# Reordering a gated DeltaNet phase: a weight split, the value taps, the norms and two block copies change places

## The chip, the cores and the metric

The kernel runs on one core of a Trainium2 chip. The metric is device time in microseconds (us) of one launch. TensorE is called PE, VectorE DVE, ScalarE ACT, GpSimd POOL, SyncE SP; SP issues the loads and stores of this phase.

## The reference

One layer of a hybrid streaming encoder for a prompt of 1024 rows and a sample of 32 rows, width 1024, all in fp32: an input LayerNorm with modulation; mixer A (gated DeltaNet, 8 heads of 128); mixer B (chunk-band softmax attention, 8 heads of 64); a gated merge; LayerNorm; a hierarchical mixture of 16 experts; LayerNorm. The change touches mixer A alone, which computes for each head:

```python
c_out, new_conv = causal_conv(u, conv_state, conv_w)      # 4 taps, on q, k and v
act = jax.nn.silu(c_out)
q = l2norm(act[..., :QK_A]) * (DKA ** -0.5);  k = l2norm(...);  v = act[..., 2 * QK_A:]
beta = sigmoid(b_raw);  g = -exp(a_log) * softplus(a_raw + dt_bias)
# in chunks, with G = cumsum(g), decay_in = exp(G_i - G_j) for i >= j:
M = where(strict, beta_i * (k k^T) * decay_in, 0)
u_v, w_k = triangular_solve(M + eye, [beta * v, beta * exp(G) * k])
qk = (q k^T) * decay_in
# scan over the chunks:
u = u_v - w_k S;   o = (q exp(G)) S + qk u;   S = S * g_last + k_dec^T u
o = o * rsqrt(mean(o * o) + eps) * norm_w * silu(z)
```

## The kernel before

The launch is a chain of phases: entry (LayerNorm, modulation), DeltaNet (mixer A), attention, merge, residual, dispatch, experts. Each engine has a program of its own, written out by hand, and the programs meet in semaphores. Within an engine the order is the order of the code: an instruction that waits holds back all that is behind it.

In phase_deltanet the 1056 rows stand in 9 tiles of 128 (the last holds the sample's 32). A pass of the outer loop, h from -1 to 7, does three things at once:

- **The recurrence of head h**, one tile (SLOTS = 9) after the other. In slot n PE multiplies WE by the state S (L1004, L1007), DVE forms u (L1275), PE multiplies by kd and PT (L1013, L1014), DVE updates S (L1279), ACT copies the output from PSUM (obuf, L770).
- **The preparation of head a = h + 1**, as generators named prep on PE, ACT and DVE. Each `yield` ends a piece; PE and ACT take one piece per slot, DVE two. Then come the stages of A2, in this order: QK, BT, B, B2, W, TT, T_O, Q, T_V, TX, WK, UV. A stage is a set of small matmuls in three PSUM groups (stg[0..2]); full[g] tells that a group is written and free[g] that ACT or DVE has evacuated it. The triangular inverse goes through BT, B, B2, W and TT, each of which needs the evacuated result of the one before.
- **The projections of later heads** (fill = products), 3 x 8 steps of 3 matmuls of 352 columns per weight block, spread between the other matmuls by slot_steps and stage_steps: mostly 6 steps per slot and 3 or 4 per stage. Results lie in two PSUM banks, which ACT empties (take).

Names that the argument needs:

- A weight block of 128 x 1024 is loaded by SP into the single buffer wraw (L574). ACT rounds it to w_high (high, L625), then DVE or POOL forms w_low = wraw - w_high (low, L1065 and L813). SP may load block w + 1 when w_low of block w is made (weights_split in weights). PE's first matmul of a block waits for the same semaphore. There are two pairs w_high and w_low and one wraw. DVE makes w_low of the blocks in by_vector: one in the slots, one behind a stage named in after_stage with the number 2, one with the number 3.
- On ACT, high(w) stands behind the third take of a block, so in head 0 to 5 one high stands behind stage BT's fill and ahead of the evacuation of stage B (evacuate_halves, L723, tile B, shown as WE).
- V taps: the convolution of v for head a is one ACT instruction (tap 0) and three on DVE (L1033, f<-raw,cw,f), each behind a stage. Then ACT applies silu (L666, L667) and PE transposes it in T_V.
- norms: PE sums the squared q over the columns (L908) into group 1 (stage SQ) after ACT's square (L672); DVE's L1130 (qe) reads it. Group 1 was last used by T_ET, which DVE empties with nine instructions, three per group (off_diagonal, L1058, tile N).
- RT and R: the diagonal blocks of the inverse, copied by ACT (L707, L711) after DVE's last transposes (x_done, L1137). Stage BT waits for RT, stage TT for R.
- yat (L1195) is the square of obuf; its sum, ssq, leads to the output's norm (L1197 to L1203).

Of the kernel before, what the change touches and what calls it, by code (L numbers as in the profile page):

```python
# [397 lines left out]
def phase_deltanet(nc, c):  # L398
# [16 lines left out]
    QB, KB, VB, ZB = range(4)  # L415
# [12 lines left out]
    EARLY = 2  # L428

    in_slots = [first_job[h] + 1 for h in range(-1, HA - 1)]  # L430
    after_stage = {"QK": 2, "W": 3}
    by_vector = sorted(in_slots + [first_job[h] + n for h in range(-1, HA - 1) for n in after_stage.values()
                                   if first_job[h] + n < first_job[h + 1] + (n == 2)])
    by_pool = [w for w in range(EARLY, NEXT + 1) if w not in by_vector]
# [29 lines left out]
    for h in range(-1, HA):  # L464
        a = h + 1
# [9 lines left out]
    with ExitStack() as ctx:  # L475
        def buf(name, shape):
            return sb(nc, ctx, name, shape)
# [8 lines left out]
        Dm, EG, ET, N, TT, kt, kd, PT, UV = (buf(n, [P, PAD]) for n in  # L486
                                             ("Dm", "EG", "ET", "N", "TT", "kt", "kd", "PT", "UV"))
# [4 lines left out]
        B, B2 = we[:, 0:TILES * HB2], we[:, PAD:PAD + TILES * HB2]  # L492
# [60 lines left out]
        def evacuated(eng, a, stage):  # L553
            for g in range(NGRP):
                eng.wait_ge(free[g], use[a, stage, g] + 1)
# [7 lines left out]
        with nc.Block() as block:  # L563
# [53 lines left out]
            def _(act):  # L617
# [56 lines left out]
                def prep(a):  # L674
                    if a > 0:
                        tap(a, QB)
                    yield
                    silu(a, KB)
                    yield
                    act.wait_ge(s["dm_min"], a + 1)  # L680
                    act.activation(Dm[:, :], Dm[:, :], ACT.Exp).then_inc(s["dm"], 1)
                    yield
                    if a > 0:
                        act.wait_ge(s["r"], a)
                    evacuated(act, a, "KK")
                    for r in range(RPB):
                        x = act.activation(blk[r * BS:(r + 1) * BS, 0:TILES, :],
                                           by_tile(ET)[r * BS:(r + 1) * BS, :, r * BS:(r + 1) * BS], ACT.Copy)
                    x.then_inc(s["blk_in"], 1)
                    yield  # L690
                    silu(a, QB)
                    square(a)
                    yield
                    act.wait_ge(s["cols"], a + 1)
                    act.activation(col[:, 1, :], col[:, 0, :], ACT.Sqrt).then_inc(s["rk"], 1)
                    if a > 0:
                        tap(a, VB)
                    yield
                    yield
                    yield  # L700
                    for g in range(NGRP):
                        src = take_from(act, a, "T_K", g)
                        act.activation(grp(kt, g), src[:, 0:W3], ACT.Copy).then_inc(free[g], 1)
                    yield
                    act.wait_ge(s["x_done"], a + 1)
                    for r in range(RPB):
                        x = act.activation(hby(RT)[r * BS:(r + 1) * BS, :, r % 2 * BS:(r % 2 + 1) * BS],  # L707
                                           blkT[r * BS:(r + 1) * BS, :, :], ACT.Copy)
                    x.then_inc(s["rt"], 1)
                    for r in range(RPB):  # L710
                        x = act.activation(hby(R)[r * BS:(r + 1) * BS, :, r % 2 * BS:(r % 2 + 1) * BS],  # L711
                                           blk[r * BS:(r + 1) * BS, 0:TILES, :], ACT.Copy)
                    x.then_inc(s["r"], 1)
# [46 lines left out]
                for h in range(-1, HA):  # L760
                    a, done = h + 1, 0
                    part = prep(a) if a < HA else iter(())
                    for n in range(SLOTS):
                        next(part, None)
                        if h >= 0:
                            r = rows_of(n)
                            if n == 0 and h > 0:
                                act.wait_ge(full[NGRP - 1], use[h - 1, "T_O", NGRP - 1] + 1)
                            act.wait_ge(s["o"], NCHUNK * h + n + 1)
                            act.activation(obuf[0:r, n, :], ob[(NCHUNK * h + n) % 2][0:r, 0:P], ACT.Copy).then_inc(s["o_taken"], 1)  # L770
                        now = done + sum(slot_steps(h, n))
                        for i in range(subs_done(h, done), subs_done(h, now)):
                            take(i)
                        done = now
                    for _ in part:
                        pass
                    for i, stage in enumerate(A2):
                        if a < HA:
                            if stage == "B":
                                evacuate_halves(a, "B", B)  # L780
                            if stage == "TT":
                                evacuate_corners(a)
                            if stage == "T_O":
                                silu(a, VB)
                            if stage == "Q":
                                evacuate_upper(a, "Q", lambda g: hgrp(Q, g)[HALVES[0], :].rearrange("p (t n) -> p t n", n=HB2))
                            if stage == "TX":
                                evacuate_upper(a, "TX", lambda g: grp3(TT, g)[HALVES[0], :, HB2:P])
                            if stage == "WK":
                                for g in range(NGRP):  # L790
                                    src = take_from(act, a, "WK", g)
                                    act.activation(WE[:, G3 * g:G3 * g + G3, 0:P], src[:, 0:W3].rearrange("p (t n) -> p t n", n=P),
                                                   ACT.Copy).then_inc(free[g], 1)
                            if stage == "UV":
                                evacuate(a, "UV", UV)
                            if stage == "Q" and a + 1 < HA:
                                tap(a + 1, KB)
                        if h >= 0 and stage == "B2":
                            act.wait_ge(s["ms"], h + 1)
                            act.activation(ssq[:, 2, :], ssq[:, 1, :], ACT.Sqrt).then_inc(s["rms"], 1)  # L800
                        now = done + stage_steps(h, i)
                        for k in range(subs_done(h, done), subs_done(h, now)):
                            take(k)
                        done = now
# [33 lines left out]
            def _(pe):  # L838
# [63 lines left out]
                def norms(a):  # L902

                    pe.wait_ge(s["sq"], a + 1)
                    pe.wait_ge(free[1], use[a, "SQ", 1])
                    for t in range(TILES):
                        for rows in HALVES:
                            mm = pe.matmul(stg[1][rows, t:t + 1], tl(sqq, t)[:, rows], c.consts[:, C_ONE, 0:1], start=True, stop=True)  # L908
                    mm.then_inc(full[1], 1)

                def prep(a):
                    yield
                    pe.wait_ge(s["actv"], 3 * a + 1)
                    stage(a, "KK", mul(f[KB], f[KB]))
                    yield
                    yield
                    evacuated(pe, a, "KK")
                    stage(a, "T_ET", turn(ET))
                    yield
                    yield  # L920
                    yield
                    norms(a)
                    yield
                    stage(a, "T_K", turn(f[KB]))
                    yield
# [61 lines left out]
                for h in range(-1, HA):  # L987
                    a = h + 1
# [35 lines left out]
            def _(dve):  # L1024
# [48 lines left out]
                def prep(a):  # L1073
# [51 lines left out]
                    dve.wait_ge(s["x_one"], a + 1)  # L1125
                    for j in range(1, HALF - 1):
                        eliminate(j)
                        if j == 8:
                            src = take_from(dve, a, "SQ", 1)
                            dve.tensor_scalar(qe[:, a % 2, :], src[:, 0:TILES], float(P * RMS_EPS), float(P * RMS_EPS * L2_EPS),  # L1130
                                              ALU.mult, ALU.add).then_inc(free[1], 1)
                        if j in (4, 7, 10):
                            yield
# [16 lines left out]
                def second(h, a, name):  # L1150
                    if a < HA:
# [16 lines left out]
                            combine_halves(a, "W", A1T, A1T, ALU.add)  # L1168
                        if name == "QK":
                            combine(a, "QK", PT, Dm, ALU.mult)  # L1170
                        if name in ("BT", "B", "TT"):
                            tap(a, VB, 1 + ("BT", "B", "TT").index(name))
                        if name == "B":
                            evacuated(dve, a, "T_K")
                            if a > 0:
# [85 lines left out]
                for h in range(-1, HA):  # L1261
                    a = h + 1
# [1538 lines left out]
```

## Time and profile before

| | us |
|---|---|
| median of 3 runs (lowest, highest) | 1872.63 (1868.97, 1874.63) |
| profiled execution, its time | 1868.97 |
| its span, first to last instruction | 1867.0 |
| PE busy in the span | 1691.3 (91%) |
| DVE busy | 1082.6 (58%) |
| ACT busy | 759.2 (41%) |
| POOL busy | 149.1 (8%) |

The profile is one execution. Busy time says how long an engine had an instruction in work; it says nothing of which engine waits for which. Spans of PE are modelled with pipelined ends, so two matmuls of 0.32 us can start 0.16 us apart. A row of a timeline has the start, the time, the engine, the line, the operation and its tiles; in square brackets stands how long the engine was idle before it and which instruction released it.

### The profile page before, as it was taken

The page shows a single profiled execution, that of the slowest core. Times are in us where ns is not written, and L with a number is a line of the kernel's source. Part 1 is how long each engine was busy: PE and PEld are TensorE (multiplying, and loading weights), DVE is VectorE, ACT ScalarE, POOL GpSimd, SP SyncE. Part 2 cuts the span into 40 slices and gives each one's busy share as a digit, 9 for nine tenths or more (in the row PEclk, how much of TensorE's full clock was granted, in tenths as well). Part 3 has the DMA queues.
Part 4 walks back from the last instruction along what each step waited for, and adds up shares of the span by engine and source line. Part 5 has one row for each costly group of instructions (what it writes and reads, how often), then busy time and mean ns, then how long its engine had stood idle before and what let it go on. Part 6 is the DMA issues. An engine that isn't in the chain of part 4 may idle for free. (4 is left out here: it accounts for less than half of the span.)

```text
span 1867.0 us, 31609 instructions
## 1 busy us (share of the span) xinstructions
PE 1691.3 (91%) x11965; PEld 1464.0 (78%) x11966; DVE 1082.6 (58%) x2273; ACT 759.2 (41%) x1465; POOL 149.1 (8%) x143
## 2 busy tenths in 40 slices
PE   5799999999999999899988999999979946999990
PEld 2599999999999989688764999998967734666660
DVE  5566865868568682445445111044359975776776
ACT  3456555555655552445444222121031104444444
POOL 0100000000000001000000000000000003343340
PEclk8899999999999999899999999999989957999995
DMA  9411112021120110310326221022063347988866
GB/s 344 139 62 52 49 51 76 24 65 40 60 71 25 70 40 26 122 56 29 129 77 253 99 97 46 29 87 80 23 228 116 113 164 288 308 261 270 249 178 217
DMA packets 69027, 219.76 MB, mean 118 GB/s; under 512 B 8580, under 2 KB 14364, under 8 KB 64804
## 3 DMA queue, kind: packets, MB, share of 16 engines
q1 hardware_dynamic: 61268, 190.20, 28.7%
q0 software_dynamic: 7632, 27.79, 6.1%
q8 instruction: 88, 1.44, 0.3%
q14 instruction: 39, 0.32, 0.1%
HBM read 178.11 MB, written 42.48 MB: 118 GB/s over the span
## 5 line engine op out<-in xcount | busy, mean ns | idle before, releaser
L142 PE MATMUL bk<-hT_high,w_high 128*128 128x352 f32 x840 | 294.4, 351 | 1.1 <-DVE ssq L1252 1.1
L144 PE MATMUL bk<-hT_high,w_low 128*128 128x352 f32 x840 | 271.9, 324 | 0.0
L143 PE MATMUL bk<-hT_low,w_high 128*128 128x352 f32 x840 | 271.6, 323 | 0.0
L142 PEld LDWEIGHTS bk<-hT_high,w_high 128*128 128x128 f32 x840 | 159.4, 190 | 5.3 <-DVE ssq L1252 1.2
L143 PEld LDWEIGHTS bk<-hT_low,w_high 128*128 128x128 f32 x840 | 159.9, 190 | 0.0
L144 PEld LDWEIGHTS bk<-hT_high,w_low 128*128 128x128 f32 x840 | 159.0, 189 | 0.0
L142 PE MATMUL pg<-hT_high,w_high 128*128 128x352 f32 x384 | 124.7, 325 | 5.8 <-PEq L1358 5.8
L143 PE MATMUL pg<-hT_low,w_high 128*128 128x352 f32 x384 | 123.7, 322 | 0.0
L144 PE MATMUL pg<-hT_high,w_low 128*128 128x352 f32 x384 | 123.5, 322 | 0.0
L1033 DVE SCALAR_TENSOR_TENSOR f<-raw,cw,f 128x1059 f32<-128x1059 f32 x72 | 97.1, 1349 | 9.7 <-ACT f L661 8.6
L2551 ACT ACTIVATE ws_high<-wgu 128x1024 fp32r x78 | 76.8, 1048 | 45.2 <-issue 41.6
L2616 DVE TENSOR_TENSOR ws_low<-wgu,ws_high 128x1024 fp32r<-128x1024 f32 x78 | 90.8, 1219 | 3.8 <-ACT ws_high L2551 2.1
L2528 PE MATMUL psD<-wdn,aTx 128*128 x192 | 87.0, 596 | 0.0
L1275 DVE TENSOR_TENSOR u<-UV,bk 128x128 f32<-128x128 f32 x72 | 20.4, 283 | 114.0 <-PE bk L1004 112.6
L2454 POOL TENSOR_TENSOR wait_cell<-wait_cell 128x1 f32<-128x1 f32 x27 | 19.7, 731 | 815.9 <-DVE idx L2592 815.9
L142 PEld LDWEIGHTS pg<-hT_high,w_high 128*128 128x128 f32 x384 | 72.6, 189 | 6.7 <-issue 6.7
L142 PE MATMUL psU<-ws_high,xs_high 128*128 128x512 f32 x150 | 67.2, 448 | 7.9 <-DVE xs_low L2607 4.7
L1888 DVE TENSOR_TENSOR w_low<-wx,w_high 128x512 fp32r<-128x512 f32 (+1 forms) x32 | 18.6, 621 | 96.1 <-ACT w_high L1867 96.1
L143 PEld LDWEIGHTS pg<-hT_low,w_high 128*128 128x128 f32 x384 | 72.7, 189 | 0.0
L144 PEld LDWEIGHTS pg<-hT_high,w_low 128*128 128x128 f32 x384 | 72.5, 189 | 0.0
L1496 ACT ACTIVATE pr<-sx,num 128x640 f32<-128x640 f32 (+5 forms) x72 | 50.6, 702 | 53.8 <-DVE num L1681 51.1
L142 PE MATMUL py<-wo_high,mix_high 128*128 128x512 f32 (+1 forms) x144 | 58.6, 407 | 11.3 <-DVE wo_low L2090 9.8
(463 smaller groups left out, 4095.0 us busy)
## 6 DMA issues: line engine op xcount, KB each, us to landing
wgu<-in_w_gu SPq DMA_DIRECT2D x16, 2048.0 KB, 10.0
wraw<-in_w_gdn SPq DMA_DIRECT2D x32, 512.0 KB, 3.6
wdn<-in_w_dn SPq DMA_DIRECT2D x16, 1024.0 KB, 14.5
wm<-in_w_mod SPq DMA_DIRECT2D x8, 1024.0 KB, 7.7
tmp_x<-x SPq DMA_DIRECT2D x16, 512.0 KB, 5.2
spare<-in_w_mod SPq DMA_DIRECT2D x12, 512.0 KB, 8.6
Dm<-tmp_g_rows SPq DMA_DIRECT2D x8, 576.0 KB, 5.3
EG<-tmp_g_rows SPq DMA_DIRECT2D x8, 576.0 KB, 6.1
```

Source lines behind the costliest of these rows:

```text
L142: pe.matmul(out, lh, rh, start=start, stop=False)
L143: pe.matmul(out, lh, rl, start=False, stop=False)
L144: return pe.matmul(out, ll, rh, start=False, stop=stop)
L1033: ins = dve.scalar_tensor_tensor(out=f[b][:, 0:CONVW], in0=raw[b][:, k:k + CONVW], scalar=cw[:, a, b, k:k + 1], in1=f[b][:, 0:CONVW], op0= ...
L1275: dve.tensor_tensor(u[:, n % 2, :], tl(UV, n), sw[:, 0:P], ALU.subtract).then_inc(s["u"], 1)
L1496: act.activation(pr[tile(p, t) % 2][e][:, 0:nk], x[e][:, 0:nk], ACT.Exp, scale=SCALE, bias=num[:, e, 1:2], accum_out=num[:, e, 2:3]).then_ ...
L1888: dve.tensor_tensor(lo[:, half(j, h), :], raw[j % 2][:, half(j, h), :], plain(hi[:, half(j, h), :]), ALU.subtract).then_inc(w_split, 1)
L2454: pool.tensor_tensor(waits[:, 0:1], waits[:, 1:2], waits[:, 1:2], ALU.add).then_inc(pdone, 1)
L2528: mm = pe.matmul(psD[:, h * 512:(h + 1) * 512], aT[b][:, i, :], c.wdn[:, bass.ds(place, 1), i, h * 512:(h + 1) * 512].rearrange("p a c -> ...
L2551: act.activation(flat2(ws[b][0][:, PIECE * i:PIECE * (i + 1), :]), raw(place, i), ACT.Copy).then_inc(w_high, 1)
L2616: x = dve.tensor_tensor(flat2(low[:, part, :]), raw(place, i), plain(flat2(high[:, part, :])), ALU.subtract)
```

## The change

Five edits in phase_deltanet:

- after_stage has its first entry under BT and no longer under QK: DVE makes that w_low behind all of its work for stage BT.
- ACT's prep loses the yield between the copies of T_K and those of RT and R: RT and R are copied in slot 8, ahead of that slot's output and projection.
- ACT's silu of V is called in stage TT and no longer in T_O.
- PE's norms come one slot earlier; DVE's qe follows elimination step 7 and no longer 8.
- The three V taps on DVE stand behind QK, B and B2 and no longer behind BT, B and TT.

```diff
--- before.py
+++ after.py
@@ -428,7 +428,7 @@
     EARLY = 2
 
     in_slots = [first_job[h] + 1 for h in range(-1, HA - 1)]
-    after_stage = {"QK": 2, "W": 3}
+    after_stage = {"BT": 2, "W": 3}
     by_vector = sorted(in_slots + [first_job[h] + n for h in range(-1, HA - 1) for n in after_stage.values()
                                    if first_job[h] + n < first_job[h + 1] + (n == 2)])
     by_pool = [w for w in range(EARLY, NEXT + 1) if w not in by_vector]
@@ -701,7 +701,6 @@
                     for g in range(NGRP):
                         src = take_from(act, a, "T_K", g)
                         act.activation(grp(kt, g), src[:, 0:W3], ACT.Copy).then_inc(free[g], 1)
-                    yield
                     act.wait_ge(s["x_done"], a + 1)
                     for r in range(RPB):
                         x = act.activation(hby(RT)[r * BS:(r + 1) * BS, :, r % 2 * BS:(r % 2 + 1) * BS],
@@ -780,7 +779,6 @@
                                 evacuate_halves(a, "B", B)
                             if stage == "TT":
                                 evacuate_corners(a)
-                            if stage == "T_O":
                                 silu(a, VB)
                             if stage == "Q":
                                 evacuate_upper(a, "Q", lambda g: hgrp(Q, g)[HALVES[0], :].rearrange("p (t n) -> p t n", n=HB2))
@@ -918,8 +916,8 @@
                     stage(a, "T_ET", turn(ET))
                     yield
                     yield
-                    yield
                     norms(a)
+                    yield
                     yield
                     stage(a, "T_K", turn(f[KB]))
                     yield
@@ -1125,7 +1123,7 @@
                     dve.wait_ge(s["x_one"], a + 1)
                     for j in range(1, HALF - 1):
                         eliminate(j)
-                        if j == 8:
+                        if j == 7:
                             src = take_from(dve, a, "SQ", 1)
                             dve.tensor_scalar(qe[:, a % 2, :], src[:, 0:TILES], float(P * RMS_EPS), float(P * RMS_EPS * L2_EPS),
                                               ALU.mult, ALU.add).then_inc(free[1], 1)
@@ -1168,8 +1166,8 @@
                             combine_halves(a, "W", A1T, A1T, ALU.add)
                         if name == "QK":
                             combine(a, "QK", PT, Dm, ALU.mult)
-                        if name in ("BT", "B", "TT"):
-                            tap(a, VB, 1 + ("BT", "B", "TT").index(name))
+                        if name in ("QK", "B", "B2"):
+                            tap(a, VB, 1 + ("QK", "B", "B2").index(name))
                         if name == "B":
                             evacuated(dve, a, "T_K")
                             if a > 0:
```

What DVE has in a row in head 0 (first pass with a recurrence), from the combine of QK to the combine of W, before; PT is the result of QK, UV first that of BT and then of W, WE that of B2:

```order
L1143 TENSOR_TENSOR PT<-bk,Dm 128x384 x3
L1065 TENSOR_TENSOR w_low<-wraw,w_high 128x1024
L1156 TENSOR_TENSOR UV<-bk,consts 128x192 x3
L1033 SCALAR_TENSOR_TENSOR f<-raw,cw,f 128x1059
L1195 TENSOR_TENSOR yat<-obuf 128x1152
L1033 SCALAR_TENSOR_TENSOR f<-raw,cw,f 128x1059
L1177 TENSOR_TENSOR kd<-kt,tok 128x1152
L1148 TENSOR_TENSOR WE<-bk,WE 128x192 x3
L1197 TENSOR_REDUCE ssq<-yat 128x9
L1198 SCALAR_TENSOR_TENSOR ssq<-ssq,qe 128x9
L1200 RECIPROCAL ssq<-ssq 128x9
L1148 TENSOR_TENSOR UV<-bk,UV 128x192 x3
```

And with the change:

```order
L1141 TENSOR_TENSOR PT<-bk,Dm 128x384 x3
L1031 SCALAR_TENSOR_TENSOR f<-raw,cw,f 128x1059
L1154 TENSOR_TENSOR UV<-bk,consts 128x192 x3
L1193 TENSOR_TENSOR yat<-obuf 128x1152
L1063 TENSOR_TENSOR w_low<-wraw,w_high 128x1024
L1031 SCALAR_TENSOR_TENSOR f<-raw,cw,f 128x1059
L1175 TENSOR_TENSOR kd<-kt,tok 128x1152
L1146 TENSOR_TENSOR WE<-bk,WE 128x192 x3
L1031 SCALAR_TENSOR_TENSOR f<-raw,cw,f 128x1059
L1195 TENSOR_REDUCE ssq<-yat 128x9
L1196 SCALAR_TENSOR_TENSOR ssq<-ssq,qe 128x9
L1198 RECIPROCAL ssq<-ssq 128x9
```

w_low has gone behind UV (BT) and yat; the first tap has come ahead of UV, the third stands ahead of the sum ssq.

What ACT has in a row around slot 8 of the same head, before; raw is the evacuation of a projection:

```order
L703 ACTIVATE kt<-bk 128x384 x3
L770 ACTIVATE obuf<-bk 32x128
L642 ACTIVATE raw<-bk 128x352
L707 ACTIVATE RT<-blkT 32x9x32 x4
L711 ACTIVATE R<-blk 32x9x32 x4
L644 ACTIVATE raw<-cst 128x3
L645 ACTIVATE raw<-bk 128x32
L646 ACTIVATE tail<-bk 128x3
L647 ACTIVATE tail<-bk 128x3
L648 ACTIVATE raw<-bk 128x320
L625 ACTIVATE w_high<-wraw 128x1024
L723 ACTIVATE WE<-bk 128x192 x3
```

And with the change:

```order
L703 ACTIVATE kt<-bk 128x384 x3
L706 ACTIVATE RT<-blkT 32x9x32 x4
L710 ACTIVATE R<-blk 32x9x32 x4
L769 ACTIVATE obuf<-bk 32x128
L642 ACTIVATE raw<-bk 128x352
L644 ACTIVATE raw<-cst 128x3
L645 ACTIVATE raw<-bk 128x32
L646 ACTIVATE tail<-bk 128x3
L647 ACTIVATE tail<-bk 128x3
L648 ACTIVATE raw<-bk 128x320
L625 ACTIVATE w_high<-wraw 128x1024
L722 ACTIVATE WE<-bk 128x192 x3
```

The copies RT and R have passed the slot's obuf and one raw; w_high and WE (stage B) behind them are where they were.

What PE has in a row at the change of slot 6 to slot 7, before; kt holds the squares of q, and S,WE begins a slot:

```order
L142 MATMUL bk<-hT_high,w_high 128x352
L143 MATMUL bk<-hT_low,w_high 128x352
L144 MATMUL bk<-hT_high,w_low 128x352
L908 MATMUL bk<-consts,kt 64x1 x18
L1004 MATMUL bk<-S,WE 128x128
L1007 MATMUL bk<-S,WE 128x128
```

And with the change, where slot 5 passes to slot 6:

```order
L142 MATMUL bk<-hT_high,w_high 128x352
L143 MATMUL bk<-hT_low,w_high 128x352
L144 MATMUL bk<-hT_high,w_low 128x352
L906 MATMUL bk<-consts,kt 64x1 x18
L1002 MATMUL bk<-S,WE 128x128
L1005 MATMUL bk<-S,WE 128x128
```

The norms (consts,kt) now stand ahead of the first matmuls of slot 6.

## Rows read from the trace of the kernel before

**Rows 1.** Busy time by stretch, all engines: each engine's busy time (instructions), then PEclk, DMA share, GB/s.

```profile
100.00:745.00 645.00, 638.84 (x5957) 616.09 (x5956) 436.99 (x952) 350.71 (x734) 30.05 (x27) 1.00 0.15 50
150.00:650.00 500.00, 498.31 (x4704) 481.13 (x4703) 348.80 (x753) 279.02 (x583) 19.50 (x19) 1.00 0.16 53
```

**Rows 2.** The timeline, ACT, end of head 0's slots: start, time, engine, line, instruction, [idle before].

```profile
207.15 1.80 ACT L707 ACTIVATE RT<-blkT 32x288 f32<-32x288 f32 x4
208.97 1.80 ACT L711 ACTIVATE R<-blk 32x288 f32<-32x288 f32 x4
214.01 0.21 ACT L644 ACTIVATE raw<-cst 128x3 f32<-128x3 f32 x1 [3.23 <-PE bk L144]
214.93 1.06 ACT L625 ACTIVATE w_high<-wraw 128x1024 fp32r<-128x1024 f32 x1 [0.19 <-DMA wraw<-in_w_gdn]
215.90 0.75 ACT L723 ACTIVATE WE<-bk 128x192 f32<-128x192 f32 x3
```

**Rows 3.** The tile wraw between 185 and 645 us: who waited for its load, how often.

```profile
  DMA wraw<-in_w_gdn: 1.6, 5
...
DMA to landing us min/median/max: 3.4/3.6/3.9
```

**Rows 4.** The timeline, DVE, stages QK to W of head 0.

```profile
210.21 1.22 DVE L1065 TENSOR_TENSOR w_low<-wraw,w_high 128x1024 fp32r<-128x1024 f32 x1
211.68 1.06 DVE L1156 TENSOR_TENSOR UV<-bk,consts 128x192 f32<-128x192 f32 x3 [0.26 <-PE bk L870]
212.65 1.31 DVE L1033 SCALAR_TENSOR_TENSOR f<-raw,cw,f 128x1059 f32<-128x1059 f32 x1
213.88 1.35 DVE L1195 TENSOR_TENSOR yat<-obuf 128x1152 f32<-128x1152 f32 x1
...
221.14 1.06 DVE L1148 TENSOR_TENSOR UV<-bk,UV 128x192 f32<-128x192 f32 x3 [0.54 <-PE bk L870]
```

**Rows 5.** The timeline, PE, the same stages.

```profile
213.81 0.32 PE L142 MATMUL bk<-hT_high,w_high 128*128 128x352 f32 x1
...
217.21 1.26 PE L870 MATMUL bk<-WE,UV 64*64 64x64 f32 x36
...
223.35 0.33 PE L870 MATMUL bk<-UV,R 64*64 64x64 f32 x4
```

**Rows 6.** The timeline, DVE and PE, slots 5 and 6 of head 0.

```profile
192.63 2.41 DVE L1058 SCALAR_TENSOR_TENSOR N<-bk,c,consts 128x128 f32<-128x128 f32 x9
193.84 0.38 PE L1004 MATMUL bk<-S,WE 128*128 128x128 f32 x2
...
197.70 1.22 PE L908 MATMUL bk<-consts,kt 128*64 128x1 f32 x36
```

**Rows 7.** The timeline, DVE and PE, head 6.

```profile
660.59 2.42 DVE L1058 SCALAR_TENSOR_TENSOR N<-bk,c,consts 128x128 f32<-128x128 f32 x9
661.29 0.39 PE L1004 MATMUL bk<-S,WE 128*128 128x128 f32 x2
662.92 0.28 DVE L1275 TENSOR_TENSOR u<-UV,bk 128x128 f32<-128x128 f32 x1
...
686.17 0.82 DVE L1148 TENSOR_TENSOR UV<-bk,UV 128x192 f32<-128x192 f32 x3
687.25 0.33 PE L870 MATMUL bk<-UV,R 64*64 64x64 f32 x4
```

**Rows 8.** Busy time of PE by stretch: busy time (instructions), then PEclk, DMA share, GB/s.

```profile
825.00:830.00 5.00, 3.24 (x44) 1.00 0.00 0
830.00:835.00 5.00, 5.00 (x40) 1.00 0.62 206
...
890.00:895.00 5.00, 4.15 (x40) 1.00 0.00 0
895.00:900.00 5.00, 4.09 (x30) 0.67 0.01 3
900.00:905.00 5.00, 5.00 (x21) 0.64 0.87 319
```

More of the change, by code:

```diff
@@ L920, in prep @@
                     yield
+                    norms(a)
                     yield
-                    norms(a)
                     yield
```

## The prediction

> **What bounds the kernel now.** I read the busy times by stretch first, since the page's shares are means over phases. All edits lie in the gated DeltaNet phase, about 70 to 750 us. From 100 to 745 us TensorE (PE) is busy 638.84 of 645 us, VectorE (DVE) 437 and ScalarE (ACT) 351; from 150 to 650, where heads 0 to 5 run, PE is busy 498.31 of 500, at full granted clock [rows 1]. There the weight-split projections fill every gap between the small stage matmuls, so PE is the bound and holds back nothing worth 2 us in six heads. This decides the whole argument: moving work earlier on DVE or ACT can give next to nothing, and whatever makes PE wait is paid in full. So I looked for waits that are nearly late already, in the timelines of ACT, DVE and PE over one head (head 0; heads 0 to 5 repeat it every 78.6 us).
>
> There is one: ACT's split of the next weight block waits for its load. The row has "0.19 <-DMA wraw" [rows 2], and 5 such waits sum to 1.6 us in these heads, with a load landing 3.4 to 3.9 us after issue [rows 3]. The chain is: DVE makes w_low of block n; only then may SyncE load block n+1 into the single buffer wraw; ACT then makes w_high of n+1; and behind that, in ACT's program order, stands the evacuation of stage B (L723), on which PE's stage B2 waits. It has no slack at its start: w_low begins at 210.21 [rows 4], w_high at 214.93, the evacuation at 215.90 [rows 2], B2 on PE at 217.21 [rows 5].
>
> **The change, part by part.** Nothing is added or removed; 8 of the 22 w_low, 24 V taps, 8 norms and 8 RT/R groups change place.
>
> (a) w_low of the second block moves from behind QK to behind BT on DVE. In front of it now stand a V tap, BT's three evacuations and, from head 0 on, the square of obuf into yat. In head 0 [rows 4]: QK's combine ends where w_low begins now, 210.21; the tap takes 213.88 - 212.65 = 1.23, to 211.44; BT's evacuation waits for PE as it does now and begins at 211.68, ends at 212.65; yat takes 1.35 and a wait for its own end, some 0.1: 1.45, to 214.10. So w_low begins 3.9 us later, at 214.10, and ends at 215.32 (1.22).
> - PE's first matmul of that block is the one at 213.81 [rows 5], which waits for w_low's semaphore: it waits about 1.5 us.
> - SyncE's load is issued at 215.3 and lands with the same distance as now. From w_low's begin to w_high's begin is 214.93 - 210.21 = 4.72; so w_high begins at 218.82, the B evacuation 0.97 later, and ends after 0.75 [rows 2], at 220.54. B2 on PE, with 0.05 for the semaphore, at 220.6 in place of 217.21: 3.4 us late, of which 1.5 are the first wait and 1.9 a second one.
> DVE's own total ahead of B2 is the same (the same pieces in another order), so nothing of it comes back. Behind B2, PE is full again until the next head, so 3.4 us per head stay lost.
>
> (b) The norms (18 column sums on PE) move from the end of slot 6 to the end of slot 5. They write PSUM group 1 and must wait until DVE has emptied group 1 of T_ET, the sixth of nine operations that begin at 192.63 and take 2.41: 192.63 + 6/9 x 2.41 + the last one's tail = about 194.3. PE would come to them at 193.84, where slot 6's first matmul starts now [rows 6]. Wait: 0.45 us in each of heads 0 to 5. It delays PE, and by the same 0.45 QK and BT; w_low is behind BT, so it comes 0.4 later as well and the delay of B2 adds: 3.4 + 0.4 = 3.8 us per head. Bounds of this term: 0 (hidden, were T_ET emptied in time) and 0.7 us.
>
> (c) ACT copies RT and R (207.15 to 210.77) before the output of slot 8 and the next projection evacuation. The copies wait for x_done in both orders, so they don't move; the two others come 3.6 us later, at about 211.9. The next evacuation waits until 214.01 for PE [rows 2], so 2 us of cover remain, and yat's wait for the slot's output (211.5) is met before 212.65. Cost nothing; if the cover were gone, 1 us per head.
>
> (d) The V taps come earlier, the third ahead of the sum of squares. DVE's combine of W began at 221.14 after 0.54 us of waiting for PE [rows 4]. Now: 221.14 - 0.54 + 3.8 + 1.23 = 225.6, end at 226.6. PE's stage TT, which waits for it, would come at 223.35 + 3.8 = 227.15 [rows 5]. Cover 0.5 us: nothing, at most 0.3 per head if durations stretch. The silu of V stands in the same place among ACT's instructions (nothing of ACT's lies between its old and its new place), so it neither gives nor costs. qe one elimination step earlier: 0.1 us of DVE, hidden.
>
> **Ends of the phase.** The first pass (h = -1) has no yat, so w_low begins 2.2 us later, ahead of PE's need, and its stage B evacuation is ahead of w_high on ACT: about 0.2. Head 6 has half the fill on PE and DVE sets the pace there. The norms' wait: T_ET is emptied at 660.59 + 1.65 = 662.25 while PE comes at 661.29 [rows 7]. The norms take about 1.15 [rows 6], so the matmul on which DVE's next u waits begins at 663.4, and u some 0.4 later, at 663.8 in place of 662.92 [rows 7]: 0.9 late, and DVE is full from there on. The third V tap then stands ahead of W's combine (686.17), on which PE's TT at 687.25 directly follows [rows 7]: +1.2. w_low of head 6 is not needed before the next head. Together 2.1.
>
> Sum of waits: 6 x 3.8 + 0.2 + 2.1 = 25.1 us. Bounds for the six heads: 2.6 us each (if the square of obuf ran in 0.7 less and the norms waited for nothing) to 4.5 (with c or d uncovered): 15.6 to 27.0.
>
> **The clock.** PE now stands still twice in a head, 1.5 and 1.9 us with some 3 us of work between. In this trace PE stood still 1.76 us between 825 and 830 us (5 - 3.24) and the granted clock stayed at 1.00; it stood still 0.85 and 0.91 us between 890 and 900 us, and means of 0.67 and 0.64 followed, so part of those stretches ran at the lower level, 1.2 GHz [rows 8]. The new stops are twice as long in sum, and the rows show both outcomes, so I take a drop in 3 of the 6 heads. Its price: 0.64 over 5 us is 1.8 us lost at most; 1.6 with the part that small stage matmuls take. 3 x 1.6 = 4.8; bounds 0 and 9.6 (a drop in each head).
> The Trainium skill, "TensorE: Matmul & The Clock Gate", section "HAM oscillation — how this bites in real kernels", tells of a kernel whose every tile waited for a load, with the clock lowered again at every tile. [...]
>
> Sum: 25.1 + 4.8 = 29.9 us. The profiled execution took 1868.97 us (span 1867.0 and 2 us around it); 1868.97 + 29.9 = 1898.9. It was the fastest of the three runs, whose median is 3.7 higher, so the median may lie up to 3.7 above.
>
> **Rivals.**
> 1. The clock falls in every head: 25.1 + 9.6 = 34.7, 1903.7 us. For it: the skill's case and the second pair in rows 8. Against it: the first pair.
> 2. The clock never falls: 1894.1 us.
> 3. The late load is partly covered: the load lands sooner, or the projection fill ahead of B2 is worth more than I count. Then the first wait (1.5) and the norms (0.45) stay, 6 x 2 + 2.3 = 14, 1883. Against it: rows 3 show no load under 3.4 us.
> 4. The move of w_low has no consequence, for instance because BT and the square of obuf come early enough: only the norms cost, 6 x 0.45 + 2.3 = 5, 1874. Against it: BT's row waits for PE already, and can't be earlier.
> 5. Not slower: the earlier taps and copies take away waits that PE has today. Mechanism: in the first pass and head 6 PE waits for DVE and ACT; over 100 to 745 us it is idle 6.2 us [rows 1] (645 - 638.84), of which such chains could give back at most half, 3 us: 1866. It decides only if w_low still ends before 213.81, that is, if it came 2.4 us later and not 3.9. Against it: the three pieces of 1.23, 0.97 and 1.45 in front of it.
>
> **How the numbers follow.** Forecast (drop in some heads, 1896 to 1902) 0.38; rival 1 0.20; rival 2 0.20; rival 3 0.12; rival 4 0.05; rival 5 0.03; 0.02 for something larger. About 0.3% (5.6 us) is what a measurement of this kernel can tell from no change. Slower by more: 0.93; within: half of rival 4 and some of 5, 0.04; faster 0.03. The range of 8 in 10 leaves out rivals 4 and 5 and parts of 3 and 1, and takes in the offset of the median: 1884 to 1909.
>
> **What the profile of the changed kernel would show.** PE busy in 150 to 670 us falls from 99.7% to about 95%, with two idle times per head: one before a projection matmul (L142) released by DVE w_low, near 1.5 us, and one before stage B2 released by ACT's B evacuation, near 1.9. ACT's w_high in that place waits for the load for nearly 4 us (now 0.2 to 0.7). A wait of 0.45 us before the norms, released by DVE's N. The period of a head is 82.4 us or, with a lowered clock, 84. I am wrong if the period stays at 78.6, or if B2 waits for something else than the load's chain.

## The result, and the profile after

The changed kernel takes 1902.87 us (median of 4 runs, 1900.96 to 1910.50); the kernel before, in the same comparison, 1873.63 (4 runs, 1868.97 to 1878.57). The ratio is 1.0155, with a 95% interval of 1.0130 to 1.0181: slower by 29 us. The profiled execution took 1903.03 us with a span of 1901.0, 34.0 more than the span before; the profile before came from that kernel's fastest run, so the two medians lie closer than the two spans.

From the page of the changed kernel: busy time by engine, and a group of section 5 (after the first bar busy us and mean ns of one, after the second the idle time ahead of the group and what ended most of it):
```profile
span 1901.0 us, 31602 instructions
...
PE 1700.8 (89%) x11965; PEld 1470.3 (77%) x11966; DVE 1083.4 (57%) x2273; ACT 759.0 (40%) x1465; POOL 151.6 (8%) x143
...
L142 PE MATMUL bk<-hT_high,w_high 128*128 128x352 f32 x840 | 296.9, 353 | 9.2 <-DVE w_low L1063 8.1
```
The projection matmuls now have a releaser: DVE's w_low, for 8.1 us in all. Line numbers are one or two lower than before.

The stretch in which heads 0 to 5 run, in the windows of the changed kernel (columns as in [rows 1]):
```profile
150.00:650.00 500.00, 474.85 (x4443) 456.42 (x4442) 334.01 (x724) 261.25 (x547) 17.13 (x18) 0.99 0.14 47
```
PE was busy 498.31 of 500 us at full clock [rows 1]; it is busy 474.85 now, at a mean of 0.99. The same stretch in PE's waits (total us, times, longest):
```profile
PE bk L868 <- ACT WE L722: 13.9, 6, 4.0
PE bk L142 <- DVE w_low L1063: 8.1, 6, 1.3
PE bk L906 <- DVE N L1056: 2.5, 6, 0.4
```
Three waits, each once in a head, where there were none. They are 24.5 us together, of the 25.2 that are idle. In the timeline of PE, head 0 (start, duration, idle before in brackets), they look like this:
```profile
194.60 1.22 PE L906 MATMUL bk<-consts,kt 128*64 128x1 f32 x36 [0.42 <-DVE N L1056]
...
215.97 0.43 PE L142 MATMUL bk<-hT_high,w_high 128*128 128x352 f32 x1 [1.35 <-DVE w_low L1063]
...
216.65 1.26 PE L868 MATMUL bk<-N,RT 64*64 64x64 f32 x36
...
221.43 2.14 PE L868 MATMUL bk<-WE,UV 64*64 64x64 f32 x36 [1.89 <-ACT WE L722]
```
B2, the last row, began at 217.21 before [rows 5], so it is 4.2 late; 0.4 of that is the norms' stop. The timelines of the two engines that it waits for, first DVE:
```profile
212.33 1.06 DVE L1154 TENSOR_TENSOR UV<-bk,consts 128x192 f32<-128x192 f32 x3 [0.16 <-PE bk L868]
213.31 1.35 DVE L1193 TENSOR_TENSOR yat<-obuf 128x1152 f32<-128x1152 f32 x1
214.69 1.23 DVE L1063 TENSOR_TENSOR w_low<-wraw,w_high 128x1024 fp32r<-128x1024 f32 x1
```
and ACT:
```profile
214.95 0.45 ACT L648 ACTIVATE raw<-bk 128x320 f32<-128x320 f32 x1
219.46 1.06 ACT L625 ACTIVATE w_high<-wraw 128x1024 fp32r<-128x1024 f32 x1 [4.06 <-DMA wraw<-in_w_gdn]
220.43 0.75 ACT L722 ACTIVATE WE<-bk 128x192 f32<-128x192 f32 x3
```
That is the main loss in one picture (the norms' 0.42 us stand apart from it). w_low frees wraw 4.5 us later than in [rows 4], its load lands 3.5 us behind it, ACT stands still for 4.06 us at w_high (0.19 in [rows 2]), and the evacuation that PE needs stands behind it in program order, though PE had written its input (stage B, the row at 216.65 with 1.26 us) by 217.9. The waits on tile wraw, 185 to 670 us, say the same for all heads (waits, then the landing of the loads), against 1.6 us in [rows 3]:
```profile
  DMA wraw<-in_w_gdn: 26.9, 6
...
DMA to landing us min/median/max: 3.5/3.6/5.6
```
A head's time can be read from PE's last stage T_O. Before, it begins 78.55 us apart; now the six steps from head 0 to head 6 are 84.16, 82.62, 86.04, 84.45, 82.65 and 72.63 (69.99 before). A step holds the stops of the head that it leads to. The two near 82.63 (heads 2 and 5) are heads whose clock stays up; the three longer ones (heads 1, 3 and 4), and head 0, have a lowered clock, so it is four heads of six in this execution. Windows on PE alone (stretch, us, busy, granted clock, DMA), behind the stop before B2, head 0 and then head 2:
```profile
221.00:223.00 2.00, 1.57 (x31) 0.63 0.00 0
223.00:225.00 2.00, 2.00 (x16) 0.52 0.00 0
389.00:391.00 2.00, 1.26 (x37) 1.00 0.00 0
391.00:393.00 2.00, 2.00 (x13) 1.00 0.00 0
```
0.52 is close to the lower level, 1.2 GHz; head 2 stays at 2.4.

### The profile page after: what moved, and what is told of

Read it like the earlier page. It is cut to its first block and busy times, and to the rows that moved or that the text cites. A ratio compares the mean times of both kernels' runs of the same rounds, so it can differ in the third digit from the quotient of the medians.

```text
span 1901.0 us, 31602 instructions
## 1 busy us (share of the span) xinstructions
PE 1700.8 (89%) x11965; PEld 1470.3 (77%) x11966; DVE 1083.4 (57%) x2273; ACT 759.0 (40%) x1465; POOL 151.6 (8%) x143
```

## The experiments

All times in this section are medians, with the kernel before measured on the same chip beside them. "Before" as a base means that only the edit shown is made; "full change" means that it is made on top of the changed kernel.

**1. Full change with w_low back behind QK.** Theory L: the late w_low and the load chain cost nearly all. Its rival: the other moves cost as well.
```diff
-    after_stage = {"BT": 2, "W": 3}
+    after_stage = {"QK": 2, "W": 3}
```


> The full change, with the second w_low of each head back behind stage QK on DVE (a V tap now stands in front of it, since taps keep their new places). Theory L (the late w_low and the load, w_high and B evacuation behind it cost the time): w_low begins 1.23 (tap) + 0.42 (norms' wait) later than before the change and not 4.5, ends at 213.1 in head 0's time, ahead of PE's need (no first wait); w_high 1.65 late, B evacuation ends at 218.3 against PE's need at 217.6, so 0.7 us at B2 and 0.4 at the norms per head, 6 x 1.1 + head 6's 2.6 = 9.3: about 1883 against 1873.6 before. Granted clock back at 1.00 in 150 to 650 us. Rival N (the norms' earlier place costs most) and rival V (the taps' new places cost most): both stay in, so the time stays near 1903.


Measured: 1885.11 us against 1871.39, ratio 1.0078 (1.0052 to 1.0103). PE's waits, 150 to 650 us:
```profile
PE bk L868 <- ACT WE L722: 6.1, 6, 1.2
PE bk L906 <- DVE N L1056: 2.5, 6, 0.4
```
Half of the loss is gone, and half is not. B2 still waits about 1 us a head (0.7 were expected): the V tap that moved to behind QK now stands ahead of w_low and puts off the load by its own 1.23 us. The period is 80.1, 1.55 above before, and the clock stays at 1.00 from 150 to 650 us. Head 6 takes 75.06 and not 72.6 as expected: an unforeseen cost of 2.5 there, taken up in experiments 5 and 8.

**2. Before with w_low behind BT alone.**
```diff
-    after_stage = {"QK": 2, "W": 3}
+    after_stage = {"BT": 2, "W": 3}
```


> The kernel before with one edit: the second w_low of each head behind BT on DVE. Theory L: with the taps in their old places a tap stands between BT's evacuation and the square of obuf, so w_low begins at 215.3 in head 0's time, 1.2 us later than I forecast for the full change; first wait 2.7 us, B2 at 221.9 in place of 217.2: 4.6 us per head, 28 us, and with a lowered clock in most heads 1.5 each, 34 to 37: 1902 to 1911. One edit alone costs as much as the five, or more. Rivals N and V: the edit alone gives at most half of the loss, under 1888.


Measured: 1907.88 against 1871.39, ratio 1.0202 (1.0173 to 1.0232). PE's waits, 150 to 660 us:
```profile
PE bk L142 <- DVE w_low L1065: 15.5, 6, 2.6
PE bk L870 <- ACT WE L723: 8.5, 6, 2.0
```
This one line costs at least as much as the whole change. With a tap behind BT as well, w_low is later still, so the first stop is 2.6; the second, 0.4 to 2.0, is what is left of the same delay. The clock is lowered in all six heads, in three (0, 3 and 4) already behind the first stop and in the others behind the second, of 1.9. In heads 0 and 4 the second stop is only 0.4 and 0.5, since PE comes to B2 later at the lowered clock. The change's earlier taps thus make its main cost smaller.

**3. Before with the norms one slot earlier.**
```diff
                     yield
                     yield
-                    yield
                     norms(a)
+                    yield
                     yield
...
-                        if j == 8:
+                        if j == 7:
```


> The kernel before with one edit: PE's norms one slot earlier, DVE's qe one elimination step earlier. Theory: a wait of 0.42 us before the norms in each of heads 0 to 5 (released by DVE's N) and 0.92 in head 6; with 0.15 for each new stop, as the full change showed, 6 x 0.57 + 1 = 4.4 us, ratio 1.0024. Rival: hidden, ratio 1.000; the rival that the norms carry a fifth or more of the full loss: 1.004 and up.


Measured: 1876.65 against 1871.76, ratio 1.0023 (1.0009 to 1.0038), and in PE's waits, 150 to 650 us:
```profile
PE bk L908 <- DVE N L1058: 2.5, 6, 0.4
```
The period is 79.02 in four of the five steps between heads 0 and 5, 0.47 more: the term of the sum as it was worked out. The fifth, to head 1, is 79.71, and ACT's timeline shows why:
```profile
296.19 1.06 ACT L625 ACTIVATE w_high<-wraw 128x1024 fp32r<-128x1024 f32 x1 [1.21 <-DMA wraw<-in_w_gdn]
```
That load landed 4.5 us after its issue, and B2 behind it waited 0.64 us. The kernel before, where no load took over 3.9, has the same chain.

**4. Before with the V taps earlier.**
```diff
-                        if name in ("BT", "B", "TT"):
-                            tap(a, VB, 1 + ("BT", "B", "TT").index(name))
+                        if name in ("QK", "B", "B2"):
+                            tap(a, VB, 1 + ("QK", "B", "B2").index(name))
```


> The kernel before with one edit: the three V taps behind QK, B and B2. Theory L: the first tap now stands ahead of w_low (behind QK), so w_low and the load come 1.23 us later, B evacuation ends at 217.9 against B2's 217.2: 0.7 us per head, 4.2, and head 6 gets 1.2 from the third tap ahead of W's combine: 5.4, about 1879. Rival V: 15 us or more, over 1888. No lowered clock.


Measured: 1877.39 against 1871.39, ratio 1.0031 (1.0011 to 1.0051). PE's waits for ACT's WE in 150 to 650 us are 5.6 us in 6 waits, none above 1.2, and the clock stays up; a head is 1.0 longer, where 0.7 were expected. Experiment 1's reading is confirmed: the tap ahead of w_low puts off the load, and B2 waits for it in every head.

**5. Before with the RT/R copies and the silu of V earlier.** The prediction priced this at nothing.
```diff
-                    yield
                     act.wait_ge(s["x_done"], a + 1)
...
-                            if stage == "T_O":
                                 silu(a, VB)
```


> The kernel before with two edits on ACT: the yield between the copies of T_K and of RT and R is gone, and the silu of V is called in stage TT. Since the V taps are in their old places, the silu waits for the third tap of TT and stands in the same place in ACT's program. Theory: nothing, ratio 0.9995 to 1.0005, period of heads 0 to 5 78.55 as before; PE has no new wait for raw. Rival: the 3.6 us by which slot 8's projection evacuation comes later are not covered, 1 us per head, ratio 1.003.


Measured: 1876.86 against 1871.76, ratio 1.0028 (1.0016 to 1.0039). A miss. Heads 0 to 5 are unchanged (period 78.55). Head 6 takes 73.42 in place of 69.99: 3.4 us, where the medians differ by 5.1, with an interval of 3.0 to 7.3; no other new wait of this phase was found. ACT there, first in the kernel before:
```profile
674.10 1.05 ACT L625 ACTIVATE w_high<-wraw 128x1024 fp32r<-128x1024 f32 x1
675.04 1.79 ACT L707 ACTIVATE RT<-blkT 32x288 f32<-32x288 f32 x4
```
and in this run:
```profile
676.83 1.80 ACT L710 ACTIVATE R<-blk 32x288 f32<-32x288 f32 x4
...
679.29 1.06 ACT L625 ACTIVATE w_high<-wraw 128x1024 fp32r<-128x1024 f32 x1
```
DVE:
```profile
680.38 1.23 DVE L1063 TENSOR_TENSOR w_low<-wraw,w_high 128x1024 fp32r<-128x1024 f32 x1 [3.64 <-ACT w_high L625]
681.52 0.88 DVE L1154 TENSOR_TENSOR UV<-bk,consts 128x192 f32<-128x192 f32 x3
```
and PE:
```profile
681.93 1.78 PE L868 MATMUL bk<-N,RT 64*64 64x64 f32 x36 [2.47 <-DVE UV L1154]
```
In head 6 the copies now come ahead of w_high; DVE comes to w_low behind QK, finds w_high missing and stands still for 3.64 us with BT's combine behind it, and PE's B waits for that. The granted clock is 0.61 and 0.53 in the two stretches of 2 us behind that wait.

**6. Full change with ACT's w_high behind the evacuation of B.** If the second stop comes from program order on ACT, and not from the load as such, it must vanish with the load as late as ever.
```diff
                     if j == NJ - 1:
-                        high(i // NJ + 2)
+                        if hold[0]:
+                            held.append(i // NJ + 2)
+                        else:
+                            high(i // NJ + 2)
...
+                        if stage == "B":
+                            while held:
+                                high(held.pop(0))
...
+                        hold[0] = stage == "BT"
...
+                        hold[0] = False
```


> The full change, with ACT's w_high of the third block behind the evacuation of stage B and no longer ahead of it; all else as in the change. Theory L, its ACT part: PE's wait before B2 (13.9 us in the six heads) goes, the wait for w_low (1.35 per head) and for the norms (0.42) stay, the two stops no longer add up to a lowered clock: 6 x 1.8 + 2.6 + 0.2 = 13.6, about 1887. Rival D (B2 is late because DVE's stage work is late, not because of the evacuation behind the load): 1900 or more. Rival W (w_high itself is now too late for its own w_low, so the wait moves there): a new wait of PE for the third block's w_low, 1895 or more.


Measured: 1884.43 against 1871.39, ratio 1.0079 (1.0051 to 1.0106). ACT's timeline, head 0:
```profile
216.51 1.03 ACT L727 ACTIVATE WE<-bk 128x192 f32<-128x192 f32 x3 [1.85 <-PE bk L878]
...
218.73 1.06 ACT L625 ACTIVATE w_high<-wraw 128x1024 fp32r<-128x1024 f32 x1 [1.18 <-DMA wraw<-in_w_gdn]
```
and PE's waits, 150 to 660 us:
```profile
PE bk L142 <- DVE w_low L1073: 8.1, 6, 1.3
PE bk L916 <- DVE N L1066: 2.5, 6, 0.4
```
The load is as late and nobody on PE waits for it; the first stop and the norms stand as they were. The period is 80.63, with the clock at 1.00 in heads 0 to 5. So the 4.08 by which a head of the change is longer (82.63 less 78.55) divide into 2.08 and 2.00, and the second part is the evacuation queued behind a wait for a DMA. Without that stop the clock isn't lowered in any of them.

**7. Full change with w_low behind BT, but ahead of yat.** This takes away the first stop alone.
```diff
+                    if name == "BT":
+                        stage_low(h, name)
                     if h < 0:
                         return
...
-                        stage_low(h, name)
+                        if name != "BT":
+                            stage_low(h, name)
```


> The full change, with the second w_low ahead of the square of obuf (yat), still behind BT's evacuation: 1.4 us earlier than in the change. Theory L: w_low ends at 214.5 in head 0's time and PE's wait for it (1.35 per head) is gone; the load's chain is 1.4 earlier too, but PE comes to B2 1.5 earlier, so the wait at B2 stays at about 2.0: 0.42 + 2.0 + 0.3 = 2.7 us per head, period 81.3, 16 in six heads, 2.8 for the ends: ratio 1.010. The granted clock stays at 1.00 in most heads, since one stop of the two is gone. Rival (the wait at B2 follows from the first wait): both go, ratio 1.004.


Measured: 1895.11 against 1871.76, ratio 1.0121 (1.0101 to 1.0141). No wait for w_low is left in heads 0 to 5, and the one before B2 stands: 13.6 us in 6. The part of the expectation on the clock missed: with one stop in a head and not two, it is lowered in four of six heads all the same. The stops that it followed are 1.93, 2.00, 3.78 and 1.99 us, those that it did not 1.81 and 2.06. B2 in heads 2 and 5, and PE's windows there (as above):
```profile
383.09 2.11 PE L868 MATMUL bk<-WE,UV 64*64 64x64 f32 x36 [2.00 <-ACT WE L722]
633.37 1.26 PE L868 MATMUL bk<-WE,UV 64*64 64x64 f32 x36 [2.06 <-ACT WE L722]
...
383.00:385.00 2.00, 1.91 (x36) 0.55 0.00 0
633.00:635.00 2.00, 1.63 (x39) 1.00 0.05 8
```
A head with a full clock takes 81.13, near the 81.3 expected. Head 6 missed too: it takes 76.13, 6.1 more than before, where 2.8 were expected for both ends. DVE now stands at w_low for 1.66 us, waiting for w_high; B2's combine behind it is late, and stage W on PE waits 2.5 us for it, with a lowered clock behind. This profiled execution took 1900.19, five above the median of its kernel.

**8. Experiment 5 with w_low of head 6 alone behind BT.** It tests the explanation of experiment 5.
```diff
...
                 def stage_low(h, name):
+                    if h == HA - 2 and name in ("QK", "BT"):
+                        name = {"BT": "QK"}.get(name)
```
The two edits of experiment 5 are made as well.


> The kernel before with the two ACT edits (yield ahead of the RT and R copies gone, silu of V called in TT), and in head 6 alone the second w_low behind BT. Theory H (the 5 us of the two edits alone come from head 6, where the copies stand ahead of w_high on ACT and DVE's w_low, waiting 3.6 us for it, holds back BT's evacuation): PE's wait of 2.47 us in head 6 and the lowered clock behind it are gone, ratio 1.000, at most 1.0005; period of heads 0 to 5 78.55. Rival (the copies cost elsewhere, or the 0.3% is scatter between executions): ratio 1.002 to 1.003 again.


Measured: 1873.63 against 1872.12, ratio 1.0011 (0.9996 to 1.0025). The wait of 2.47 and the lowered clock are gone, head 6 takes 70.78, and a wait of 1.9 for B2's combine on DVE is left where 0.8 stood (w_low stands ahead of it now). The median is above the 1.0005 expected at most, with an interval that holds 1, so the reading rests on the trace. Of the 3.4 us in head 6, 2.6 went with that chain: copies, w_high, w_low, BT's combine. The full change, in which w_low is behind BT, hides it: there DVE finds w_high ready in head 6.

**9. The change with its losses mended.** The full change, with the norms and qe at their old place, w_low directly behind QK's combine and ahead of the tap in the first pass and heads 0 to 5, and behind BT in head 6.
```diff
...
                             combine(a, "QK", PT, Dm, ALU.mult)
+                            if h < HA - 2:
+                                stage_low(h, name)
                         if name in ("QK", "B", "B2"):
...
```


> The full change without its three costs: the norms back in their old place, the second w_low directly behind QK's combine (ahead of the V tap) in the first pass and heads 0 to 5, and behind BT in head 6. The taps, the copies and the silu stay where the change puts them. Theory L + H: heads 0 to 5 have their period of 78.55 back, nothing is gained by the earlier taps since PE is full; head 6 keeps 1.3 us for the third tap ahead of W's combine: ratio 1.0007, at most 1.001. Rival 5 of the forecast (the earlier taps and copies give something back once the waits are gone): ratio 0.999 or less. Rival V (the taps cost by themselves): 1.002 and up.


Measured: 1875.33 against 1872.12, ratio 1.0014 (0.9998 to 1.0029). The stretch of 150 to 650 us in its windows:
```profile
150.00:650.00 500.00, 498.41 (x4730) 481.01 (x4729) 346.06 (x752) 279.92 (x588) 20.61 (x19) 1.00 0.16 53
```
498.41 of 500 busy, as before, and a period of 78.55: everything that the change costs in heads 0 to 5 is named, and the earlier taps and copies give nothing back. Head 6 keeps 1.27; PE waits 1.26 there for W's combine, behind the third V tap. The ratio is above the 1.001 expected at most, but its interval holds that too. No version here beats the kernel before; with 1.7 us of idle PE in the 500 of heads 0 to 5 there is little for an order of DVE and ACT to win. A second wraw buffer, which might cut the chain at its root for 4 KB more in each partition, wasn't tried.

## Why the prediction was right, and where it was not

The forecast was 1898.9 us with a range of 1884 to 1909; the median is 1902.87. The medians differ by 29.2, and 29.9 were forecast, but that they come so close is in part luck. Against the profiled execution, from which the forecast was worked out, PE's last T_O of the phase is 35.4 us late.

- **(a), w_low.** As argued: both stops are where they were put, with their releasers, 1.35 for 1.5 and 1.89 for 1.9, and experiment 6 shows that the second is program order on ACT. w_low itself began at 214.69: 214.10 was worked out for (a) and 0.45 comes from (b), so 0.14 are over. Experiment 2 makes this edit alone and loses as much as the whole change.
- **(b), the norms.** 0.42 for 0.45; shown alone by experiment 3.
- **The size of a head.** 3.8 was forecast, 4.08 measured, though the three idle rows sum to 3.66 in head 0. PE loses more at a stop than its idle row shows (experiment 3's wait of 0.42 made the period 0.47 longer); that ends of matmuls are modelled is a likely reason, not a shown one. Six heads: 1.7 us too little.
- **(c), the copies: this step failed.** "Cost nothing" was read from head 0, with 2 us of cover, and carried over to head 6. There w_high stood ahead of the copies, and alone the move costs 3.4 us in that head. The sum did not suffer only because w_low's own move hides it but for 0.25 us (yat waits that long there for obuf, which now stands behind the copies), and the prediction did not see that. That the silu of V stands in the same place holds: ACT's order behind stage TT is the same in both traces.
- **(d), the taps.** Their cost in head 6 was seen: 1.3 for 1.2. "Nothing in heads 0 to 5" holds in the full change alone, where the later w_low has already been charged with the tap; with w_low at QK the tap costs 1.0 to 1.1 us a head (experiments 1 and 4). Step (a) counted it, so the sum holds.
- **The ends.** 2.64 in head 6 for 2.1, about 0.15 in the first pass for 0.2.
- **The clock: mis-sized.** The reason (two stops, 3.2 us) put a drop in 3 of 6 heads; it came in four, at 1.4 to 1.6 us each once a longer stop is taken off, some 6.0 for 4.8. Experiment 7 takes from that reasoning its ground: one stop of 1.93 is enough, and one of 2.06 is sometimes not. Experiment 2 has the drop in all six heads. The case that rival 1 draws on (the Trainium skill, "TensorE: Matmul & The Clock Gate", section "HAM oscillation — how this bites in real kernels") is no measure for these stops: each wait for a load there is given as some 3 to 5 us. Of that size are here only 3.96 in head 3 and 3.78 in experiment 7, and the clock fell behind both; behind the shorter ones it fell in some heads and not in others.
- **Not foreseen: a late load.** In head 3 this load landed 5.6 us after its issue (3.5 to 3.7 in the other heads), and B2 waited 3.96, 2.0 more than in head 2. In head 4 it waited 2.22, 0.3 more. The kernel before had no load above 3.9; experiment 3 shows that a late one costs there too.

These make up the difference: 1.7 + 1.2 + 2.3 + 0.5 = 5.7 above 29.9, against 5.5 measured. The counts of drops and of late loads are those of one execution. The phases behind took 1.3 less than in the profile before, which brings the span to 34.0; why is not settled. Rivals 2, 3 and 4 fall with the windows and the waits, rival 5 with experiment 9; rival 1, the clock in every head, is what experiment 2 shows; the change has it in four of six.

## What to carry to other kernels

A wait of 0.2 us in a profile can be the end of a chain with hardly any slack. Follow it from the instruction that frees a single buffer, through the load, to what stands behind the waiting instruction on its in-order engine: here w_low began 4.5 us later and B2 4.2, while moving one instruction out from behind the wait (experiment 6) gave half of the loss in these heads back.

A cover read in one iteration holds for the iterations of that form alone. The last one, with another balance between engines, wants its own timeline, and a move that hides another's cost there must be measured alone to be seen.

## What the runs showed of the hardware

- The granted clock can fall behind a single stop of about 2 us of PE, but does not each time: in experiment 7 it fell after 1.93, 1.99, 2.00 and 3.78, and stayed after 1.81 and 2.06; in the changed kernel it fell after 1.89, 1.90, 2.22 and 3.96, and stayed after 1.93 and 1.96. In experiment 6, with stops of 1.34 and 0.42 in a head, it never fell in heads 0 to 5. A drop cost 1.4 to 1.6 us.
- One load of 512 KB landed 5.6 us after its issue in place of 3.6 in head 3 of the changed kernel. The load at the same place landed 5.4 us after its issue in experiment 7, 5.0 in experiment 2 and 4.7 in experiment 6, and 3.6 in the kernel before. A packet of instruction fetching lies in that stretch, but one lies also beside loads that landed in 3.5 to 3.7, so its presence alone does not explain it; the cause stays open.
